# Key rows copied on chip by GpSimd, and the value bank of a forgetting head summed by VectorE, in a hybrid attention layer

## The diff under test

The high key rows are stored once instead of twice: `kd` holds high and low rows of a head, `kA` is loaded with both (high above low), and GpSimd copies `kA`'s high rows into `kB` (`copy_k`), for which TensorE waits ahead of the first product with `kB` of a head. On the query side `qA` then has the high part in both halves and `qB` the low part. For the forgetting heads ScalarE no longer copies the value bank in two halves; VectorE sums the bank's pairs of quarters into `g_st`, GpSimd moves 64 partitions of the result and adds them.

```diff
-        order.extend({1: [("load_k", 0)], 3: [("load_v", 0)], 5: [("load_k", 1)]}.get(i, []))
+        order.extend({1: [("load_k", 0)], 3: [("load_v", 0)], 4: [("copy_k", 0)], 5: [("load_k", 1)], 7: [("copy_k", 1)]}.get(i, []))
...
         turn(i, 5)
         order.append(("exp", i + 1, 3))
+        if i + 2 <= last:
+            order.append(("copy_k", i + 2 - NH))
...
-        K_STORES = 5 * 16
+        K_STORES = 4 * 16
...
-                    for e in range(2):
-                        for copy in range(2):
-                            dst = k_twice_d[2 * ct + e, copy].rearrange("r (s t) -> r s t", t=P)[:, pair, :]
-                            sp.dma_start(dst, hi[e * HD:(e + 1) * HD]).then_inc(k_stored[idx % 2], 16)
-                    dst = kl_d[ct * P:(ct + 1) * P, :].rearrange("r (s t) -> r s t", t=P)[:, pair, :]
-                    sp.dma_start(dst, lo).then_inc(k_stored[idx % 2], 16)
+                    for part, src in enumerate((k_hi, k_lo)):
+                        for e in range(2):
+                            dst = kd[2 * ct + e, part].rearrange("r (s t) -> r s t", t=P)[:, pair, :]
+                            sp.dma_start(dst, f32(src[e * HD:(e + 1) * HD, idx % 2, :]).rearrange("r (s t) -> r s t", t=P)).then_inc(k_stored[idx % 2], 16)
...
-                    sp.dma_start(f32(kA[:, h % 2, :]), k_twice_d[h].rearrange("a r t -> (a r) t")).then_inc(k_loaded[h % 2], 16)
-                    sp.dma_start(f32(kB[0:HD, h % 2, :]), kl_d[ h * HD:(h + 1) * HD, :]).then_inc(k_loaded[h % 2], 16)
+                    sp.dma_start(f32(kA[:, h % 2, :]), kd[h].rearrange("a r t -> (a r) t")).then_inc(k_loaded[h % 2], 16)
...
+                    elif step == "copy_k":
+                        h = what[0]
+                        gp.wait_ge(k_loaded[h % 2], 32 * (h // 2 + 1))
+                        if h >= 2:
+
+                            gp.wait_ge(s_done, score_no["score", NH + h - 2, 5] + 1)
+                        nc.gpsimd.tensor_copy(kB[0:HD, h % 2, :], f32(kA[0:HD, h % 2, :])).then_inc(k_copied, 1)
...
                         if kind == FOX:
-                            nc.gpsimd.tensor_tensor(moved[mine, :], g_st[mine, 0, :], moved[mine, :], ALU.add).then_inc(rows_added, 1)
-                            gp.wait_ge(rows_added, h + 1)
+                            nc.gpsimd.tensor_copy(moved[mine, 0:PT_], g_st[other, h % 2, 0:PT_]).then_inc(rows_moved, 1)
+                            gp.wait_ge(rows_moved, h + 1)
...
+                        if kind == FOX:
+                            nc.gpsimd.tensor_tensor(att[mine, i // 2 % 2, :], g_st[mine, h % 2, 0:PT_], moved[mine, 0:PT_], ALU.add).then_inc(att_ready, 1)
...
                             nc.tensor.matmul(o, qA[FOX][:, h, blk], kA[:, h % 2, cols], start=True, stop=False)
+                            if c == 0:
+                                pe.wait_ge(k_copied, h + 1)
                             last = nc.tensor.matmul(o, qB[0:rows, h, blk], kB[0:rows, h % 2, cols], start=False, stop=not own)
...
-                        if kind == FOX:
-                            nc.scalar.activation(qB[0:HD, 2 * i:2 * i + 2, :], src[0:HD], ACT.Copy, scale=SCALE)
                         nc.scalar.activation(qA[kind][:, 2 * i:2 * i + 2, :], src, ACT.Copy, scale=SCALE).then_inc(turn_act, 1)
...
                         nc.scalar.activation(moved[mine, :], ps[other, VALUE, :], ACT.Copy).then_inc(moved_ready, 1)
-                        if kind == FOX:
-
-                            act.wait_ge(g_stored, 4 * 16)
-                            nc.scalar.activation(g_st[mine, 0, :], ps[mine, VALUE, :], ACT.Copy).then_inc(value_free, 1)
...
-                        if kind == SWA:
+                        if kind == FOX:
+                            dv.wait_ge(used_p, value_no["value", i, GROUPS[kind] - 1] + 1)
+                            dv.wait_ge(g_stored, 4 * 16)
+                            if h >= 2:
+                                dv.wait_ge(att_ready, i - 1)
+                            src = ps[:, VALUE, :].rearrange("p (b a t) -> p b t a", b=2, a=2)
+                            nc.vector.tensor_reduce(g_st[:, h % 2, 0:PT_].rearrange("p (b t) -> p b t", b=2), src, AX.X, ALU.add).then_inc(value_free, 1)
+                        else:
```

More of the change, by code:

```diff
@@ L295, in build @@
     wd_no = {u: n for n, u in enumerate(wd_units)}
-    k_twice_d = nc.dram_tensor("k_hi_twice", (NH, 2, HD, T), F32).ap()
-    kl_d = nc.dram_tensor("k_lo_rows", (W, T), F32).ap()
+    kd = nc.dram_tensor("k_parts", (NH, 2, HD, T), F32).ap()
     vd = nc.dram_tensor("v_parts", (NH, P, NB, 2 * HD), F32).ap()
@@ L476, in build @@
         v_loaded = [sem(f"v_loaded{i}") for i in range(2)]
+        k_copied = sem("key_hi_rows_copied")
         turned = sem("turned")
@@ L488, in build @@
         value_free = sem("value_bank_read")
-        rows_added = sem("value_rows_added")
+        rows_moved = sem("value_rows_moved")
         att_ready = sem("head_ready")
@@ L645, in store_k @@
                     sp.wait_ge(k_lo_ready, idx + 1)
-                    hi, lo = (f32(x[:, idx % 2, :]).rearrange("r (s t) -> r s t", t=P) for x in (k_hi, k_lo))
                     pair = slice(s0, s1 + 1, s1 - s0)
-                    for e in range(2):
-                        for copy in range(2):
-                            dst = k_twice_d[2 * ct + e, copy].rearrange("r (s t) -> r s t", t=P)[:, pair, :]
-                            sp.dma_start(dst, hi[e * HD:(e + 1) * HD]).then_inc(k_stored[idx % 2], 16)
-                    dst = kl_d[ct * P:(ct + 1) * P, :].rearrange("r (s t) -> r s t", t=P)[:, pair, :]
-                    sp.dma_start(dst, lo).then_inc(k_stored[idx % 2], 16)
+                    for part, src in enumerate((k_hi, k_lo)):
+                        for e in range(2):
+                            dst = kd[2 * ct + e, part].rearrange("r (s t) -> r s t", t=P)[:, pair, :]
+                            sp.dma_start(dst, f32(src[e * HD:(e + 1) * HD, idx % 2, :]).rearrange("r (s t) -> r s t", t=P)).then_inc(k_stored[idx % 2], 16)
                 def store_v(n, b):
@@ L841, in _ @@
                         gp.wait_ge(value_free, i + 1)
+                        other = slice(HD, P) if h % 2 == 0 else slice(0, HD)
                         if kind == FOX:
-                            nc.gpsimd.tensor_tensor(moved[mine, :], g_st[mine, 0, :], moved[mine, :], ALU.add).then_inc(rows_added, 1)
-                            gp.wait_ge(rows_added, h + 1)
+                            nc.gpsimd.tensor_copy(moved[mine, 0:PT_], g_st[other, h % 2, 0:PT_]).then_inc(rows_moved, 1)
+                            gp.wait_ge(rows_moved, h + 1)
                         if i >= 4:
@@ L848, in _ @@
                         parts = moved[mine, :].rearrange("p (b a t) -> p b a t", b=2, a=2)
-                        nc.gpsimd.tensor_tensor(att[mine, i // 2 % 2, :].rearrange("p (b t) -> p b t", b=2), parts[:, :, 0, :], parts[:, :, 1, :],
-                                                ALU.add).then_inc(att_ready, 1)
+                        if kind == FOX:
+                            nc.gpsimd.tensor_tensor(att[mine, i // 2 % 2, :], g_st[mine, h % 2, 0:PT_], moved[mine, 0:PT_], ALU.add).then_inc(att_ready, 1)
+                        else:
+                            nc.gpsimd.tensor_tensor(att[mine, i // 2 % 2, :].rearrange("p (b t) -> p b t", b=2), parts[:, :, 0, :], parts[:, :, 1, :],
+                                                    ALU.add).then_inc(att_ready, 1)
                         gp.wait_ge(att_ready, i + 1)
@@ L1092, in _ @@
                             if c == 0:
-                                pe.wait_ge(k_loaded[h % 2], 48 * (h // 2 + 1))
+                                pe.wait_ge(k_loaded[h % 2], 32 * (h // 2 + 1))
                                 pe.wait_ge(mask_placed, 32)
@@ L1402, in _ @@
                         kind, h = HEADS[i]
+                        if kind == FOX:
+                            continue
                         act.wait_ge(used_p, value_no["value", i, GROUPS[kind] - 1] + 1)
-                        act.wait_ge(mask_placed, 32)
+                        act.wait_ge(c_stored, 48)
                         if i:
@@ L1688, in _ @@
                         dv.wait_ge(turn_act, turn_act_no[key] + 1)
-                        rows = slice(HD, P)
-                        nc.vector.scalar_tensor_tensor(qA[kind][rows, 2 * i:2 * i + 2, :].rearrange("p e t -> p (e t)"), ps[rows, turn_bank[key], :], SCALE,
+                        rows, lo = (slice(HD, P), qA[SWA]) if kind == SWA else (slice(0, HD), qB)
+                        nc.vector.scalar_tensor_tensor(lo[rows, 2 * i:2 * i + 2, :].rearrange("p e t -> p (e t)"), ps[rows, turn_bank[key], :], SCALE,
                                                        f32(qA[kind][rows, 2 * i:2 * i + 2, :]).rearrange("p e t -> p (e t)"),
```

## The program it belongs to

```python
def forgetting_attention(q, k, v, cum):        # 8 heads of 64, SEQ 2048
    ...
        logits = jnp.einsum('bqhd,bshd->bhqs', qb, k).astype(jnp.float32) * scale
        logits = logits + cqb[..., None] - ck
        ...
        logits = jnp.where(mask, logits, -jnp.inf)
        p = jax.nn.softmax(logits, axis=-1)
        return jnp.einsum('bhqs,bshd->bqhd', p.astype(v.dtype), v)

def reference(x, c, positions, w_ada, b_ada, g_norm, w_in, b_f, sinks, w_o_swa, w_o_fox, w_out, g_final):
    ...
        h = rms_norm(x, g_norm[l]) * (1.0 + scale[:, None, :]) + shift[:, None, :]
        proj = h @ w_in[l]
        qa, ka, va, za, qb, kb, vb, fb, zb, ga, gb = split_cols(proj, IN_SPLITS)
        ...
        att_a = sliding_window_gqa_sinks(qa, ka, va, sinks[l])
        y_a = (att_a * jax.nn.silu(za)) @ w_o_swa[l]
        log_f = jax.nn.log_sigmoid(fb.astype(jnp.float32) + b_f[l].astype(jnp.float32))
        cum = jnp.cumsum(log_f, axis=1)
        att_b = forgetting_attention(...)
        y_b = (att_b * jax.nn.silu(zb)) @ w_o_fox[l]
        merged = jax.nn.sigmoid(ga) * y_a + jax.nn.sigmoid(gb) * y_b
        x = x + gate[:, None, :] * (merged @ w_out[l])
    return rms_norm(x, g_final)
```

## The kernel as it stood

| what | before |
|---|---|
| time, median of 3 runs | 529.07 us (528.44 to 530.13) |
| the profiled execution: its time, and its span on the slowest core | 527.04 us, 525.3 us |
| spans of the eight cores | 515.0 to 525.3 us |
| PE, DVE, ACT, POOL busy, of the span | 458.8, 352.4, 254.0, 179.1 us |
| 440 to 460 us (two forgetting heads): PE, DVE, ACT, POOL busy of 20 us | 18.40, 15.82, 17.35, 6.38 us; DMA share 0.82, 281 GB/s |
| 400 to 440 us: DMA share | 0.93 and 0.99 |
| 380 to 400 us: PE busy of 20, granted clock, DMA rate | 14.64 us, 0.89, 226 GB/s |
| key load of the third forgetting head | issued 382.30 to 383.7 us, a value load of 1024 KB right behind it |
| load of `kA`, of `kB`, per head | 1024 KB, 512 KB |
| GpSimd's part of a weight split behind the scaling of the second and third head | 407.39 and 417.55 us, 1.30 us each |
| VectorE's sum of a bank of 128x512 to 128x256 in the first stage, `k_sum` | 687 ns |
| ScalarE's copies of the value bank's halves, `moved` and `g_st` | 594 and 592 ns |

### Its profile

How to read it: one execution, slowest core, us unless ns; L and a number is a source line. 1 busy time by engine, 2 the same in 40 slices (tenths; PEclk the granted TensorE clock), 3 DMA queues, 4 the chain that set the end, 5 groups by cost and what they waited for, 6 DMA issues and landing times.

```text
span 525.3 us, 7600 instructions; the slowest of 8 cores (515.0 to 525.3 us)
## 1 busy us (share of the span) xinstructions
PE 458.8 (87%) x2630; PEld 385.2 (73%) x2630; DVE 352.4 (67%) x672; ACT 254.0 (48%) x481; POOL 179.1 (34%) x190
## 2 busy tenths in 40 slices
PE   2257688999999999999979999999978999999990
PEld 0235687999898989899857777787756766787780
DVE  2997677636867767783587645555665888747836
ACT  2221624423332515151554756665575998884523
POOL 3142451101111111122144854756512533257442
PEclk9995898999999999999989999999997999999996
DMA  8994549575467585635553553786879999724812
GB/s 234 313 314 170 181 97 270 129 245 144 135 206 210 178 251 143 183 101 139 182 159 97 165 195 101 237 240 225 241 197 271 269 255 267 314 80 137 283 62 80
DMA packets 54032, 101.12 MB, mean 192 GB/s; under 512 B 5781, under 2 KB 37973, under 8 KB 50134
## 3 DMA queue, kind: packets, MB, share of 16 engines
q1 hardware_dynamic: 53994, 100.63, 63.5%
HBM read 76.35 MB, written 24.26 MB: 192 GB/s over the span
## 4 chain that ended last, share of the span: by engine, by line
PE 60%; DVE 14%; ACT 8%; issue 7%; DMA 6%; POOL 3%; SPq 1%; DVEq 0%; ACTq 0%; POOLq 0%
PE ps L874 13%; PE ps L876 12%; PE ps L875 12%; PE ps L901 7%; PE ps L902 3%; PE ps L1120 3%; DMA xt<-in_x_t 3%; DVE acc L1459 3%; DMA raw<-in_w_values 3%; PE ps L1141 2%; DVE ada_w L1507 2%; ACT p L1389 2%; PE ps L1102 1%; ACT wd_hi L1208 1%; ACT h_own L1399 1%
## 5 line engine op out<-in xcount | busy, mean ns | idle before, releaser
L576 POOL TENSOR_TENSOR wd_lo<-raw,wd_hi 128x512 fp32r<-128x512 f32 (+1 forms) x44 | 72.5, 1648 | 72.4 <-ACT wd_hi L1208 71.6
L901 PE MATMUL ps<-h_ring,wk_hi 128*128 128x512 f32 x224 | 80.8, 402 | 2.2 <-DVE k_sum L1492 2.2
L805 POOL TENSOR_TENSOR k_lo<-k_sum,k_hi 128x256 fp32r<-128x256 f32 x32 | 23.4, 738 | 147.6 <-ACT k_hi L1243 147.6
L576 DVE TENSOR_TENSOR wd_lo<-raw,wd_hi 128x512 fp32r<-128x512 f32 x42 | 34.5, 823 | 48.3 <-ACT wd_hi L1208 48.1
L1208 ACT ACTIVATE wd_hi<-raw 128x1024 fp32r<-128x1024 f32 x44 | 46.3, 1056 | 39.7 <-PE ps L876 32.3
L874 PE MATMUL ps<-wv_hi,h_ring 128*128 128x264 f32 (+1 forms) x224 | 63.7, 285 | 0.0
L902 PE MATMUL ps<-h_ring,wk_lo 128*128 128x256 f32 x224 | 63.3, 283 | 0.0
L875 PE MATMUL ps<-wv_lo,h_ring 128*128 128x264 f32 (+1 forms) x224 | 63.3, 282 | 0.0
L876 PE MATMUL ps<-wv_hi,h_ring 128*128 128x264 f32 (+1 forms) x224 | 63.2, 282 | 0.0
L874 PE MATMUL ps<-wd_hi,h_own 128*128 128x512 f32 (+1 forms) x144 | 58.1, 404 | 3.2 <-DVE wd_lo L576 3.0
L1243 ACT ACTIVATE k_hi<-k_sum 128x256 fp32r<-128x256 f32 x32 | 13.4, 418 | 95.4 <-DMA k_lo_rows<-k_lo 53.2
(11 more groups left out here) (246 smaller groups left out, 1098.8 us busy)
## 6 DMA issues: line engine op xcount, KB each, us to landing
raw<-in_w_units SPq DMA_DIRECT2D x62, 512.0 KB, 5.0
ada_w<-in_ada_t SPq DMA_DIRECT2D x8, 1025.0 KB, 14.2
xt<-in_x_t SPq DMA_DIRECT2D x8, 1024.0 KB, 7.8
k_hi_twice<-k_hi SPq DMA_DIRECT2D x128, 64.0 KB, 2.3
v_parts<-v_st SPq DMA_DIRECT2D x16, 512.0 KB, 3.7
kA<-k_hi_twice SPq DMA_DIRECT2D x8, 1024.0 KB
v<-v_parts SPq DMA_DIRECT2D x8, 1024.0 KB, 8.1
k_lo_rows<-k_lo SPq DMA_DIRECT2D x32, 128.0 KB, 2.4
```

Of the source, the lines that this page charges most:

```text
L576: engine.tensor_tensor(lo[:, cols], raw_of(u)[:, cols], f32(hi[:, cols]), ALU.subtract).then_inc(done, 1)
L805: gp.tensor_tensor(k_lo[:, idx % 2, :], k_sum[:, idx % 2, :], f32(k_hi[:, idx % 2, :]), ALU.subtract).then_inc(k_lo_ready, 1)
L901: nc.tensor.matmul(o, wk_hi[:, k, cols], h[:, k, :], start=(k == 0), stop=False)
```

## Measured

Change in run time: +0.65%.

| | before | after |
|---|---|---|
| time, median of 20 runs each | 525.89 us | 529.90 us |
| ratio of the runs, 95% interval | | 1.0065 (1.0045 to 1.0084) |
| the profiled execution: its time, and its span on the slowest core | 527.04 us, 525.3 us | 531.41 us, 529.6 us |
| bytes moved by that core's DMA | 101.12 MB | 92.72 MB |
| forgetting stage, start of the first to start of the last score product with `kB`: slowest core; mean of the cores | 83.1 us; 80.8 us | 88.3 us; 87.4 us |

The kernel became slower by 0.65%, about 3.4 us, while it moves 8.4 MB less per core. (More executions of the kernel before stand behind this table than behind the 529.07 us ahead of the prediction.) The slowest core's span grew by 4.3 us: its forgetting stage by 5.2 us, and all the rest shrank by 0.9 us. In the mean of the cores the span grew by 3.9 us, the stage by 6.6 us.

A forecast was written before the change was run, and what follows sets the result against it. TensorE was taken to bound the forgetting heads, 9.6 us each with some 0.5 us idle. The terms summed as 529.1 - 1.4 + 3.4 + 0.7 = 531.8 us; the forecast was 531.3 us, range 526.5 to 535.5.

The forecast's parts named there:

- The copy late by 0.5 us for three heads and 1.7 us for two: Forgetting heads: GpSimd's 1.5 us copy ends after TensorE needs its rows; +4.9 us, of which waits behind it absorb 1.5.
- The load of the third head: Before the third head's first score: 4.46 us wait ends 2.2 us sooner, GpSimd's copy takes most back; -0.7 us.
- The value bank: Each forgetting head: VectorE's sum frees the bank 0.35 us later, VectorE fills to 91%; +0.1 us a head, +0.7 us.
- The end: Last head: GpSimd's chain gets over 1 us shorter, but TensorE waited only 0.36 us for it; -0.4 us.
- Key stores: Storing the keys: the change was put at -0.3 us.
- The way to the other side: Forgetting heads: ScalarE gives up 1.2 us a head, hiding the late copy; 525 us; faster by over 0.3% had chance 0.27.

## Afterwards

### Why the prediction was right, and which of its steps were wrong

The prediction was slower by 2.2 us, 531.3 us from 529.07, in a range of 526.5 to 535.5 us (its own sum gave 531.8 us). Measured were 529.90 us against 525.89 by the medians, 0.65% or 3.4 us slower by the ratio of the runs; the start from 529.07 lay 3.2 us above the later median. The direction and its main cause were right. Several terms were not, and that the total came near is in part luck: they erred in both directions.

**Main cause.** GpSimd's copy of the high key rows stands at the end of a head's loop, behind the scaling that waits for the reciprocal, just where the next head's scores need it. TensorE waited for it 9.1 us in seven waits on the slowest core (8.5 to 9.1 us on every core). With the copy ahead of that scaling in GpSimd's order, and nothing else changed, the ratio to the kernel before fell from 1.0065 to 0.9852 (520.50 us beside 528.29 on the same chip).

**The copy late by 0.5 us for three heads and 1.7 us for two, +4.9 us, of which 1.5 absorbed.** Right in mechanism and place, too small. The copy's length was drawn out from operations of 64 and 256 columns (335 and 445 ns) to 1.5 us; it took 1.89 us. The waits were 0.82 us three times, and 2.23 and 2.21 us: 6.9 us. The second head's 0.77 us wait was not counted. And nothing was absorbed. Beside the same kernel with the copy earlier, the sixth and the seventh head, with a wait of 0.8 us each, became longer by 0.9 us each. What TensorE lost at the first score came back as a wait of ScalarE (0.88 us in one head), for TensorE, ScalarE and VectorE wait for one another in turn within a head.

**TensorE's clock, which the sum left at nothing.** Beside the same kernel with the copy earlier, a 2.2 us wait made its head 2.5 us longer where the granted clock stayed at 1.00, and 3.6 to 5.1 us longer where it fell to half, as it did around 14 of these 16 waits on the eight cores. The kernel before had such a fall too, behind the wait for the third head's load, on seven of the eight cores.

**The load of the third head, -0.7 us.** It was reckoned that the 4.46 us wait would end 2.2 us sooner and the copy take most of it back. 2.5 MB had been asked for there, and not 2 MB. TensorE's own wait for the load went on the slowest core, but GpSimd's copy still stood 0.82 us for it, and TensorE's wait for the copy was 1.49 us instead of 0.8 us: -3.0 us for that head in waits. This term was undersized on the gaining side, and it offsets the ones above. The gain was less in the mean of the cores, where the load had been waited for 3.0 us (1.6 to 4.5 us).

**The value bank, +0.7 us.** Wrong in sign. VectorE's sum was expected to free the bank 0.35 us later and fill VectorE. Taken alone, this part made the kernel 0.5% faster (0.992 to 0.998). The step about the bank was right where the copy is not in the way: with the copy early the bank came free 2.44 us after the last value products of a head began, before 2.19 us, and TensorE stood 0.4 us for it in each of the last heads. Yet the heads became shorter, in the mean of the fourth to the seventh by 0.1 us in the kernel with this part alone and by 0.24 us beside the early copy. So what ScalarE gave up counted for more; that this is the reason was argued and not tried by itself. With the late copy the bank came free after 2.20 us, and the sixth and seventh head were 0.2 and 0.1 us shorter with this part than without it. The two ratios, 1.0061 without this part and 1.0065 with it, are too coarse for that.

**The end, -0.4 us.** It did not come. GpSimd's work for the last head is shorter, but its start moved: VectorE's sum stood behind other work of VectorE (until 481.78), and GpSimd's addition ended 5.6 us after the last value products began, as before. TensorE waited 0.77 us for the gated rows there, before 0.36 us.

**Key stores, -0.3 us.** Not resolved. With as many bytes and stores put back, the kernel took 521.06 us against 520.56, each known to some 1.8 us.

**The way to the other side**, 525 us because ScalarE's relief would hide the late copy, fell: the waits for the copy were 9.1 us with that relief and 9.2 us without it. A kernel faster than before lay in moving the copy.

The sum of the waits, on the slowest cores: 9.1 us for the copy, 4.5 us for the third load gone, 0.6 us else in the stage and 0.9 us less in all the rest give the 4.3 us by which the span grew. The clock stands on both sides of it, as the times from head to head show on these two cores: the second and third head became shorter by 4.3 us together, the fourth longer by 2.2 us (clock at 1.00), the fifth by 5.0 us (clock down), the sixth and seventh by 1.6 us together, and the eighth has its wait of 0.8 us. The 0.9 us are not explained; they are smaller than the spread between cores.

### What to carry to other kernels

When DMA is replaced by an on-chip copy, ask for each consumer when the copying engine gets to it in its own order, and not only how long it takes: here the same 1.89 us made TensorE wait 9 us behind a step that itself waits, and 1 to 2 us in front of it. Put such a copy as early as its source allows, into an idle stretch of that engine. Look at TensorE's clock around every new wait: two of the waits cost more than they lasted. And where two parts of a change are tried apart, compare the time from head to head in the traces as well, for gains of 0.1 us a head drown in the times of the whole kernel.

### What the runs showed of the hardware

- GpSimd's time per column was not that of its short operations: 0.57 ns a column between 64 and 256 columns of a scaling, but 0.83 ns between its copies of 256 columns (0.40 us, where nothing held them up) and of 2048 (1.885 us). The eight long copies lay within 5 ns of each other (1883 to 1888).
- Between 355 and 465 us the rate fell from 236 to 242 GB/s to 194 to 206 GB/s over the cores, by 18%, and the DMA share from 0.77 to 0.82 to 0.56 to 0.59, by over a quarter. The third head's load, from its issue to the first work that needed it, took 13.4 us on the slowest core before and 8.9 us after, 4.5 us less, where 0.5 MB at 226 GB/s are 2.2 us. These are two different cores, and no run took the bytes alone away.
- Of the 16 waits of 2.2 us (two on each core) 14 stood beside a fall of the granted clock to half (0.50 in stretches of 2 us), and two did not: the first on the slowest core (1.00 from 400 to 410 us) and the second on another. None of the sixth to eighth head's waits of 0.8 us did. What decides between the 14 and the two was not tried.
